# Two transformer blocks on one core: other order of the first loads and splits, x in five pieces, fewer taps in one strip, results in four pieces

**Profile.** One profiled execution on the slowest core, in us unless ns is written; L12 is line 12 of the kernel. 1 busy time (PEld: TensorE's weight loads), 2 busy tenths in 40 slices (PEclk: granted clock), 3 DMA queues, 4 the chain that ended last, 5 costly groups with the idle time before them and its releaser, 6 DMA issues.

```text
span 2482.9 us, 28878 instructions
## 1 busy us (share of the span) xinstructions
PE 2438.0 (98%) x11243; PEld 2000.7 (81%) x11243; DVE 1767.8 (71%) x2338; ACT 1129.1 (45%) x1497; POOL 92.5 (4%) x131
## 2 busy tenths in 40 slices
PE   8999999999999999999999999899999999999998
PEld 6888888888888888888888888567788888888886
DVE  5679868888898878788877847656677655555554
ACT  4334444444355454465743333555544443444443
POOL 2000000000000000000011000000000000000000
PEclk9999999999999999999999999999999999999999
DMA  8868776666688668878985746346688766666663
GB/s 297 269 207 273 246 227 188 194 189 193 177 276 275 196 212 286 306 238 267 309 266 172 245 131 221 110 142 205 235 263 263 245 190 195 194 190 188 190 190 124
DMA packets 276165, 545.39 MB, mean 220 GB/s; under 512 B 18263, under 2 KB 23037, under 8 KB 274492
## 3 DMA queue, kind: packets, MB, share of 16 engines
q1 hardware_dynamic: 268768, 514.91, 65.6%
q0 software_dynamic: 6128, 26.34, 3.3%
q10 hardware_dynamic: 1132, 2.29, 0.3%
HBM read 534.15 MB, written 9.32 MB: 219 GB/s over the span
## 4 chain that ended last, share of the span: by engine, by line
PE 91%; DVE 4%; ACT 2%; issue 1%; DMA 1%; ACTq 0%; POOL 0%; POOLq 0%; DVEq 0%
PE pb L2000 88%; PE pb L2004 3%; DVE wlo L1315 1%; DVE acc L1337 1%; DMA raw<-in_w_in 1%; ACT whi L876 0%; ACT sg L1037 0%; DMA ctn<-in_ctx 0%; POOL rs L639 0%; DVE sm L1840 0%; DVE x L1674 0%; DVE d_o L1563 0%; ACT x2p L1202 0%; ACTq L944 0%; ACT ppb L1165 0%
## 5 line engine op out<-in xcount | busy, mean ns | idle before, releaser
L876 ACT ACTIVATE whi<-raw 128x1024 fp32r<-128x1024 f32 x790 | 827.9, 1050 | 1131.6 <-PE pb L2000 1030.5
L1315 DVE TENSOR_TENSOR wlo<-raw,whi 128x1024 fp32r<-128x1024 f32 x790 | 951.8, 1211 | 461.1 <-ACT whi L876 457.8
L2000 PE MATMUL pb<-whi,xh 128*128 128x512 f32 (+1 forms) x1184 | 466.9, 394 | 5.7 <-DVE wlo L1315 5.7
L2000 PE MATMUL pb<-whi,xl 128*128 128x512 f32 (+1 forms) x1184 | 459.1, 388 | 0.0
L2000 PE MATMUL pb<-wlo,xh 128*128 128x512 f32 (+1 forms) x1184 | 458.5, 387 | 0.0
L1337 DVE SCALAR_TENSOR_TENSOR acc<-raw,silc,acc 128x512 f32<-128x512 f32 x480 | 344.1, 747 | 5.4
L2000 PE MATMUL pb<-whi,fh 128*128 128x512 f32 x704 | 278.1, 395 | 5.8 <-issue 2.2
L2000 PE MATMUL pb<-whi,fl 128*128 128x512 f32 x704 | 275.8, 392 | 0.0
L2000 PE MATMUL pb<-wlo,fh 128*128 128x512 f32 x704 | 275.6, 391 | 0.0
L2000 PEld LDWEIGHTS pb<-whi,xh 128*128 128x128 f32 x1184 | 223.0, 188 | 52.8 <-DVE wlo L1315 7.5
L2000 PEld LDWEIGHTS pb<-whi,xl 128*128 128x128 f32 x1184 | 222.8, 188 | 46.1
(11 more groups left out here) (409 smaller groups left out, 2795.3 us busy)
## 6 DMA issues: line engine op xcount, KB each, us to landing
raw<-in_w_in SPq DMA_DIRECT2D x376, 512.0 KB, 4.6
raw<-in_w_ada SPq DMA_DIRECT2D x192, 512.0 KB, 4.8
raw<-in_ffn_wg SPq DMA_DIRECT2D x88, 512.0 KB, 4.4
raw<-in_ffn_wu SPq DMA_DIRECT2D x88, 512.0 KB, 4.4
raw<-in_ffn_wd SPq DMA_DIRECT2D x88, 512.0 KB, 4.2
raw<-in_w_branch SPq DMA_DIRECT2D x64, 512.0 KB, 4.1
raw<-in_w_out SPq DMA_DIRECT2D x64, 512.0 KB, 4.6
scr_band<-bandt POOLq DMA_DIRECT2D x2, 1536.0 KB, 8.6
```

The lines of the kernel that those rows point to most:

```text
L876: return eng.activation(dst, src, ACT.Copy)
L1315: ins = tt(wlo[:, u, 0:d, 0:n], raw[:, l % NRAW, 0:d, 0:n], f32(whi[:, u, 0:d, 0:n]), ALU.subtract)
L2000: return eng.matmul(dst, l, r, start=start, stop=stop)
```

**Starting point.**

| what | value |
|---|---|
| median of 3 runs | 2484.84 us (2482.05 to 2484.93) |
| profiled execution | 2484.64 us |
| its span | 2482.9 us |
| PE busy | 2438.0 us (98%) |
| DVE busy | 1767.8 us (71%) |
| ACT busy | 1129.1 us (45%) |
| DMA, mean | 220 GB/s |

**Reference program.**

```python
def first_block(x, ...):
    h = x @ w_in                                    # (256, 2048) @ (2048, 18688), split into 12 parts
    y_a = pool_mixer(a_in, ...) * silu(a_gate)
    y_b = spatial_gating(u, v, ...) * silu(b_gate)
    y_c = sliding_window_attention(q, k, vv, ...) * silu(c_gate)
    y_d = conformer_conv(d_in, ...) * silu(d_gate)  # GLU, causal depthwise conv of 31 taps, layer norm, swish
    merged = sum(sigmoid(g_logits[i]) * (y[i] @ w_branch[i]) for i in range(4))
    return layer_norm(ALPHA * x + merged @ w_out, ln_g, ln_b)

def second_block(x, c, ctx, c_ctx, ...):
    mod, mod_c = silu(c) @ w_ada + b_ada, silu(c_ctx) @ w_ada + b_ada
    h, hc = modulated rms_norm of x and of ctx
    x = x + gt_a * hybrid_mixer(h, hc, ...)         # four kinds of attention over 256 + 256 tokens
    h = rms_norm(x, g_ffn) * (1 + sc_f) + sh_f
    x = x + gt_f * ((silu(h @ ffn_wg) * (h @ ffn_wu)) @ ffn_wd)
    return rms_norm(x, g_final)
```

**Modification.** ScalarE no longer issues the twelve small loads; SyncE issues them after the first six weight loads. ScalarE begins with a tiny copy of a constant instead. The first sub is split and subtracted one block of rows at a time, and TensorE waits for each. x comes in five pieces, the first two half as large. In the main loop the transposes and splits of x stand behind those of the weights. Some small work moves to later beats, and one load of GpSimd behind another wait. The strip `kv` has no adaptive sums and 1.0 taps per beat instead of 2.25, and some other strips have 0.34 sums per sub instead of 0.32. At the end the sum of squares of the first three quarters is formed earlier, the multiplication by `gfin` is done at eviction for all four quarters, and the results are scaled and stored in pieces of 512 columns.

```diff
-        ADA_RATE |= dict.fromkeys(("kv", "q0", "q1", "cg", "gD", "bD", "gC", "bC"), 0.32)
+        ADA_RATE |= dict.fromkeys(("q0", "q1", "cg", "gD", "bD", "gC", "bC"), 0.34)
...
+        x_from = (0, 1, 2, 4, 6, 8)
+        x_after = {0: 1, 1: 2, 3: 3, 5: 4}
...
-        B["par"] = 1
-        B["swT"] = (9, 10)
-        B["cw"] = 11
-        B["rel"] = ((12, 13), (18, 19))
+        B["par"] = 9
+        B["swT"] = (11, 12)
+        B["cw"] = 13
+        B["rel"] = ((14, 15), (21, 22))
...
-        TAPS = 2.25
-        B["cb"] = B["taps"] + int(248 / TAPS) + 1
+        tap_beat, x, i = [], 0.0, B["taps"]
+        while len(tap_beat) < 248:
+            x += 1.0 if subs[i][0].name == "kv" else 2.25
+            while x >= 1 and len(tap_beat) < 248:
+                tap_beat.append(i)
+                x -= 1
+            i += 1
+        B["cb"] = i
...
             def load_x(c):
-                eng.dma_start(xn[:, :, c * 512:(c + 1) * 512], xv[:, :, c * 512:(c + 1) * 512]) \
-                    .then_inc(*M.inc(S(f"x_in{c}"), "x", c, by=16))
+                cs = slice(256 * x_from[c], 256 * x_from[c + 1])
+                eng.dma_start(xn[:, :, cs], xv[:, :, cs]).then_inc(*M.inc(S(f"x_in{c}"), "x", c, by=16))
+
+            def load_small():
+                for r, n, src in rows_of:
+                    eng.dma_start(prow[r:r + n, :], src).then_inc(*M.inc(S("prow_in"), "prow", r, by=16))
...
-                if l < 3:
-                    load_x(l + 1)
+                if l in x_after:
+                    load_x(x_after[l])
+                if l == NRAW - 1:
+                    load_small()
...
-                for c in range(2):
-                    cs = slice(c * 1024, (c + 1) * 1024)
+                for c in (2, 0, 3, 1):
+                    cs = slice(c * 512, (c + 1) * 512)
                     W.wait_ge("result", tb, c)
...
-            start()
-            for kp in range(4):
+            W.wait_ge("half")
+            copy(rs[:, 23:24], mhalf[:, 0:1])
+            hi(0, 0, 1)
+            xT(0)
+            hi(0, 1, 2)
+            for kp in range(1, 4):
+                hi(kp)
                 xT(kp)
-                hi(kp)
...
-                    if hf == 1 and k < 3:
+                    if hf == 1:
...
+            lo(0, 0, 1)
+            xT(0)
+            lo(0, 1, 2)
+            for kp in range(1, 4):
+                lo(kp)
                 xT(kp)
-                lo(kp)
```

More of the change, by code:

```diff
@@ L602, in load_x @@
             def load_x(c):
-                eng.dma_start(xn[:, :, c * 512:(c + 1) * 512], xv[:, :, c * 512:(c + 1) * 512]) \
-                    .then_inc(*M.inc(S(f"x_in{c}"), "x", c, by=16))
+                cs = slice(256 * x_from[c], 256 * x_from[c + 1])
[3 more added lines that the diff above has]
+                    eng.dma_start(prow[r:r + n, :], src).then_inc(*M.inc(S("prow_in"), "prow", r, by=16))
+                eng.dma_start(relb[:, :], I["rel_bias"]).then_inc(*M.inc(S("rel_in"), "relb", by=16))
+                eng.dma_start(buck[:, :], I["k_bucket"]).then_inc(*M.inc(S("rel_in"), "buck", by=16))
+                for i, n in enumerate(("diff_lq1_2", "diff_lk1_2", "diff_lq2_2", "diff_lk2_2")):
+                    eng.dma_start(lrow[:, i, :], I[n][0].partition_broadcast(128)) \
+                        .then_inc(*M.inc(S("lrow_in"), "lrow", i, by=16))
             load_x(0)
@@ L646, in start @@
                                   pattern=[[-1, 128]], channel_multiplier=1).then_inc(*M.inc(S("ident"), "ident"))
-                W.wait_ge("x", 3)
+                W.wait_ge("x", 4)
                 eng.dma_start(cwn[:, :], I["conv_w"][0]).then_inc(*M.inc(S("cwn_in"), "cwn", by=16))
@@ L663, in start @@
                     .then_inc(*M.inc(S("pm_in"), "pm", by=16))
+                W.wait_ge("cwT")
                 eng.dma_start(pgw[:, :, :, :].rearrange("p g k n -> p (g k) n"),
@@ L666, in start @@
                     .then_inc(*M.inc(S("pgw_in"), "pgw", by=16))
-                W.wait_ge("cwT")
                 exb_load("pool_scale", 0)
@@ L876, in copy, with hi @@
                 return eng.activation(dst, src, ACT.Copy)
-            def hi(i):
+            def hi(i, a=0, b=None):
                 s, _, d, _ = subs[i]
@@ L881, in hi @@
                 u, n = i % NSPL, s.ncols
+                b = b or d
                 W.wait_ge("raw", l)
@@ L884, in hi @@
                     W.wait_ge(*sub_done(i - NSPL))
-                copy(whi[:, u, 0:d, 0:n], raw[:, l % NRAW, 0:d, 0:n]).then_inc(*M.inc(S("split_hi"), "hi", i))
+                copy(whi[:, u, a:b, 0:n], raw[:, l % NRAW, a:b, 0:n]).then_inc(*M.inc(S("split_hi"), "hi", i, a))
             def evacuate(s, tb):
@@ L940, in evacuate @@
                         .then_inc(*M.inc(S("squares"), "sq3", k, tb))
[L942 to L949, removed]
             def xT(kp):
@@ L958, in small_start @@
                 eng.activation(flat(silc[:, :, :]), par[:, 0:32], ACT.Sigmoid).then_inc(*M.inc(S("silc_act"), "sigc"))
+                yield from until(B["par"] + 2)
                 W.wait_ge("lam_sum")
@@ L1236, in final @@
                     W.wait_ge("gx", 1, tb)
-                    eng.activation(gfy[:, tb, 0:1024], gfy[:, tb, 0:1024], ACT.Copy, scale=rs[:, 22 + tb:23 + tb]) \
-                        .then_inc(*M.inc(S("result_act"), "result", tb, 0))
+                    for c in range(2):
+                        y = gfy[:, tb, 512 * c:512 * c + 512]
+                        eng.activation(y, y, ACT.Copy, scale=rs[:, 22 + tb:23 + tb]) \
+                            .then_inc(*M.inc(S("result_act"), "result", tb, c))
             def hidden():
@@ L1282, in act @@
                 beat[0] = i
-                if i + 4 < 8:
-                    xT(i + 4)
                 for s in strips:
@@ L1294, in act @@
                     hi(j)
+                if i + 4 < 8:
+                    xT(i + 4)
                 for g in chains:
@@ L1308, in until, with lo @@
                     yield
-            def lo(i):
+            def lo(i, a=0, b=None):
                 s, _, d, _ = subs[i]
@@ L1313, in lo @@
                 u, n = i % NSPL, s.ncols
[L1314 to L1317, removed]
+                b = b or d
+                W.wait_ge("hi", i, a)
+                tt(wlo[:, u, a:b, 0:n], raw[:, l % NRAW, a:b, 0:n], f32(whi[:, u, a:b, 0:n]), ALU.subtract) \
+                    .then_inc(*M.inc(S("split_lo"), "lo", i, a))
+                M.value["raw_free", l] = M.value["lo", i, a]
             def ada(p, x, l):
@@ L1556, in conv @@
                     for f in range(8):
-                        yield from until(B["taps"] + int((8 * k + f) / TAPS))
+                        yield from until(tap_beat[8 * k + f])
                         w, d = cw[:, f, k:k + 1], d_o[:, f, :]
@@ L1924, in final @@
             def final():
+                yield from until(E["wd12"] + 4)
+                for tb in XT:
+                    W.wait_ge("sq3", 2, tb)
+                    eng.tensor_reduce(rs[:, 20 + tb:21 + tb], smx[:, 1, 0, 4 * tb:4 * tb + 3], AX, ALU.add) \
+                        .then_inc(*M.inc(S("norm_dve"), "sum3", tb))
+                    W.wait_ge("sum3", tb)
+                    ts(rs[:, 20 + tb:21 + tb], rs[:, 20 + tb:21 + tb], 1.0 / 2048, EPS_RMS, ALU.mult, ALU.add) \
+                        .then_inc(*M.inc(S("norm_dve"), "mean3", tb))
                 for tb in XT:
@@ L1927, in final @@
                     W.wait_ge("sq3", 3, tb)
[L1928 to L1931, removed]
+                    W.wait_ge("mean3", tb)
+                    stt(rs[:, 22 + tb:23 + tb], smx[:, 1, 0, 4 * tb + 3:4 * tb + 4], 1.0 / 2048, rs[:, 20 + tb:21 + tb],
+                        ALU.mult, ALU.add).then_inc(*M.inc(S("var"), "var", "rms3", tb))
                     W.wait_ge("rstd", "rms3", tb)
[L1933 to L1938, removed]
-            eng.memset(mhalf[:, :], -0.5).then_inc(*M.inc(S("ones"), "half"))
-            for kp in range(4):
+                    for c in (2, 3):
+                        W.wait_ge("gx", c, tb)
+                        y = gfy[:, tb, 512 * c:512 * c + 512]
+                        ts(y, y, rs[:, 22 + tb:23 + tb], None, ALU.mult).then_inc(*M.inc(S("result"), "result", tb, c))
+            eng.memset(mhalf[:, :], -0.5).then_inc(*M.inc(S("ones"), "half"))
+            lo(0, 0, 1)
[3 more added lines that the diff above has]
+                lo(kp)
                 xT(kp)
-                lo(kp)
             chains = [small_start(), mixer(), low(("yh", "A"), ("yl", "A"), B["yA"], yh, yl, ("yT", "A")),
@@ L2008, in sub @@
                 u, n = i % NSPL, s.ncols
-                W.wait_ge("lo", i)
+                W.wait_ge("lo", i, 0)
                 if s.ktneed:
@@ L2019, in sub @@
                 for kk in range(d):
+                    if i == 0 and kk:
+                        W.wait_ge("lo", 0, kk)
                     h, l = s.stat(s.kts[a + kk], tb)
@@ L2032, in xT @@
```

(8 more changed lines are left out.)

**After the run.** The edit hardly moved the run time (-0.36%).

The change made the kernel faster: 2475.15 us (2473.61 to 2475.74, six runs) against 2484.40 us (2481.63 to 2485.99), a ratio of 0.9964 with an interval of 0.9951 to 0.9977. The difference of the medians is 9.3 us.

What follows compares the result with a forecast made beforehand. The prediction took TensorE, busy 98% of the span, as the bound, so only its idle stretches could give time. Gains of 4 + 1.4 + 3 + 1 = 9.4 us led to 2475.6 us, range 2472.5 to 2480.

Steps and rivals of the forecast that it cites:

- The feared starving of the weight stream: Rival: small loads in the weight queue, shifted taps and sums add TensorE waits of 5 us or more; about 2487 us; no own chance.
- The first matmul at 8 us: Start of the kernel: the first weight matmul was to come near 8 us instead of 11.98, 4 us gained.
- The wait near 33 us: Near 33 us: TensorE's 1.4 us wait for a subtraction, behind ScalarE's sigmoid and exp table loads, was to go.
- The strip: The 256-column strip: without sums and with 1.0 instead of 2.25 taps per beat, about 3 us was expected back.
- the two waits that the forecast wanted to remove: In the 256-column strip: TensorE's 1.8 us for a subtraction and 1.8 us for transposes of the convolution's result.
- The end: Last scaling and stores: half-size pieces, a smaller last store and a shorter chain before the scaling were to give about 1 us.
- The middle: The part with TensorE's larger waits in the attention: it was to stay as it is, with no gain counted.

**Why the total was right, and which steps were not.**

**The cause.** The kernel was held at its start by ScalarE, and later by work of VectorE and TensorE in the wrong beat (a beat is the piece of weights that TensorE is at). Moving ScalarE's small loads to SyncE, and what needs them to later beats, gave 3.5 us by itself (2479.62 against 2483.13 us on the same chip); the whole changed start gave 3.8 us. The other 5.5 to 6 us came behind the start. In the traces the new convolution taps and adaptive sums cleared the waits of the narrow strip, and the sums, which VectorE forms and TensorE then transposes, shortened a wait in the attention by coming earlier. Taps and sums alone gave 1.8 us on the kernel before (2481.31 us, with an interval that just reaches no change); with the sums put back as they were, the changed kernel took 2476.34 us instead of 2474.18. The forecast of 2475.6 us met the measured 2475.15, but by luck: a step that was left out made up for steps that were sized too large. The feared starving of the weight stream did not come; behind the start TensorE's longest new wait is 1.2 us.

**The first matmul at 8 us: right in kind, too early by 0.8 us.** It came at 8.81 us, 3.2 us earlier than before and not 4. ScalarE reached the weight piece at 6.7 us, not 6.0. Half an operation cost more than half: for one block of rows the split took 0.63 us against 1.05 for two, the subtraction 0.69 against 1.23, and the subtraction for x stood behind that one. The split by rows and the smaller pieces of x hardly mattered: without them the first matmul came at 9.27 us. The page "ScalarE: Activation LUTs" of the Trainium skill, in its section on what a table load costs, puts the load itself at about 1283 ns; the trace agrees, with 1.28 us, and what the change moved is its begin, from 7.83 to 0.80 us.

**The wait near 33 us: gone, as forecast.** But the two gains forecast for the start, 4 and 1.4 us, did not come in full: at 418.71 us of the kernel before the gain was 3.9 us, where the forecast had 5.4. At the first transposes after the first sub only 2.8 of the 3.2 us were left (13.43 against 16.23 us), since the slow first matmuls, 0.43 us apart and later 0.23, went on for longer.

**The strip: about 3 us was right in the net, by two opposite steps.** The strip itself gave 4.3 us between 660 and 795 us, since all its waits went. Then 1.4 us was lost again by 876 us: the changed placement of the sums put eight of their transposes into a beat of another attention's logits, and VectorE came late with both. A new wait of 1.2 us and one of 0.3, for one of 0.8, are half of the loss; the other half stands in the traces as busy time. With the taps alone changed, the new wait did not come, but one of 0.8 us stayed in the strip. Of the two waits that the forecast wanted to remove one was misread. What waited 1.8 us was not the transposes of the convolution's result but those of a sum (`acc`) in the same beat, while ScalarE still copied out that result (kernel before):

```profile
688.62 0.66 PE L2004 MATMUL pb<-ident,acc 128*128 128x128 f32 x4 [1.85 <-ACT d_y L876]
```

**The end: forecast 1 us, found 0.2 us.** The shorter chain to the scaling gave these: it is 3.0 instead of 3.2 us from the start of the last eviction to the scaling (2465.42 - 2462.40 and 2476.47 - 2473.26). The smaller pieces gave nothing in total. SyncE issues one store after the other, and four took 1.80 us to issue where two took 0.81. From the last issue to the end of the span it was 0.4 us less (4.1 against 4.4), which the longer issuing took back. The step that failed was to count the smaller last store and not its place in the queue. An end alone was not timed.

**The middle "should stay as it is": wrong, and by the most.** In the traces 2.7 us were gained near 1420 us. Before, a sum's transposes shared the beat with those of the attention's probabilities, which waited 2.2 us for ScalarE's exponential; after that wait the granted clock fell to a mean of 0.91 over 20 us. With the sums as changed the wait was 1.1 us and the clock stayed at 1.00. The changed taps and sums alone brought the same, the taps alone did not, and putting the old sums back into the changed kernel brought the 2.2 us wait and the 0.91 back. This is the mechanism that the forecast lacked: moving side work by a beat reaches every later beat where such work stands, not only the strip. Of the two edits of the sums it is the earlier beat that acts here, though no run tried them apart. Counted in weight matmuls in the traces, the new rate shifts the fourth to the eighth sum by differing amounts; all others stand exactly one beat earlier than before, and the one near 1417 us is the sixteenth. Why the shared beat makes the wait longer was not traced. A further 1.4 us of the profiled execution came near 1746 us, where the kernel before has the lower clock once more (0.91 over 20 us) and the changed one has not, behind a wait of 2.1 us in both. It is tied to no single edit: the start alone and the taps and sums alone each gained as much there, but had lost about as much between 1550 and 1731 us.

**What stays open.** The start alone (3.8 us) and the taps and sums alone (1.8 us) make 5.6 us, the whole change 9.3 to 10.0 us. The end explains 0.2. The traces show two more pieces, both in the run with taps and sums alone. It was 0.8 us late at 418.71 us, and that by chance: it was so already at 34 us, before the first sum, since its slow first matmuls went on for longer. And it had a wait of 1.0 us near 1384 us that the whole change does not have. The rest, some 2 us, lies within the intervals and was not settled; the drop of the clock near 1746 us may be part of it.

**What to carry to other kernels.**

At the start, look for what the engine of the first conversion does before its first data: taking the issuing of loads and two table loads out of its way gave 3.5 us here, and splitting the first tile finer almost nothing more. When side work is placed by beats, a rate changed in one strip shifts it in the strips behind it, and a changed offset in all of them, so compare every wait of TensorE, and the granted clock behind each, before and after. Splitting the last stores pays only as far as the issuing queue keeps up.

**What had not been expected of the hardware.**

One wait of 2.2 us cost more than itself: the granted clock fell behind it in all five traces that have it, and with the drop the place cost 2.7 us more than with a wait of 1.1 us. Such a drop does not follow every wait of that length: near 1746 us of the kernel before it stood behind a wait of 2.1 us, and behind the same wait of the changed kernel it did not. The issues of ScalarE's small loads ran one after the other for 7 us (0.81 to 7.80 us), and its table load waited for them; the page "Trainium Kernel Development and Optimization" of the Trainium skill says under its key constraints that the queues share the same DMA engines and that another issuing engine saves only issue time. The run that moved these loads to SyncE's queue agrees on the issue time: ScalarE's table load began at 0.80 us instead of 7.83. That the queues share the engines no run here shows.
